# Keys-major attention scores with a separate pass for the maximum

### What does this kernel compute?

```python
D_MODEL, SEQ = 1024, 2048
ATT_HEADS, ATT_KV_HEADS, ATT_DH, ATT_GROUP = 8, 2, 64, 4

def one_block(qblk):
    s = jnp.einsum('bhgqd,bhkd->bhgqk', qblk, kt).astype(jnp.float32) * scale
    p = jax.nn.softmax(s, axis=-1)
    return jnp.einsum('bhgqk,bhkd->bhgqd', p.astype(vt.dtype), vt)

for l in range(DEPTH):
    h = _rmsnorm(x, norm1_w[l])
    u = jnp.einsum('bld,de->ble', h, w_in[l])
    u_q, u_ff, u_fb, u_i, u_g, a_q, a_k, a_v = jnp.split(u, splits, axis=-1)
    o_hg = _hgrn2_group(u_q, u_ff, u_fb, u_i, u_g, lb_all[0, l], lb_all[1, l], hg_norm_w[l])
    o_att = _attention_group(a_q, a_k, a_v, q_norm_w[l], k_norm_w[l], att_norm_w[l])
    mix = jnp.concatenate([o_hg, o_att], axis=-1)
    x = x + jnp.einsum('ble,ed->bld', mix, w_out[l])
    h2 = _rmsnorm(x, norm2_w[l])
    gate, up = jnp.split(jnp.einsum('bld,df->blf', h2, w_gate_up[l]), 2, axis=-1)
    x = x + jnp.einsum('blf,fd->bld', jax.nn.silu(gate) * up, w_down[l])
return _rmsnorm(x, final_norm_w)
```

### What was edited?

The scores are made twice. A first pass (score_for_max) multiplies only the high parts of the queries with the keys, queries on the partitions, and DVE reduces it to the maximum of each query and head. The maximum is put as a 65th row beside the low part of the queries, against a row of -1 beside the high part of the keys. The second pass (score) has the keys on the partitions and four heads of 128 queries as one moving operand of 512 columns, in 32 steps of two key tiles; its exponentials are the moving operand of the products with the values. The transposes of the probabilities are gone. ACT rounds a step's exponentials (128x1024, from SBUF), DVE subtracts the remainder (128x1024, from SBUF), and GpSimd adds up the exponentials over the steps of a group; PE sums them over the partitions with a column of ones. The norms' inverse roots are a power on GpSimd instead of a square root on ACT, the recurrence's norm is one wide multiplication per tile, and the order of the w_out splits and the memory plan are changed to fit. Removed functions that stand in the listing above are left out of the diff.

```diff
-def split_queries(eng, nc, q, t):
-
-    twice = q["rotated"][:, :, :].unsqueeze(2).to_broadcast([P, AH, 2, DH])
+def round_queries(eng, nc, q, t):
+
     at = QUERY_STEPS * t
     eng.wait_ge(q["steps"], at + 7)
     for a in range(2):
         eng.tensor_copy(q["twice"][0][:, :, a, :].bitcast(F32R), q["rotated"][:, :, :]).then_inc(q["steps"], 1)
-    eng.wait_ge(q["steps"], at + 9)
-    eng.tensor_sub(q["twice"][1][:, :, :, :].bitcast(F32R), twice, q["twice"][0][:, :, :, :]).then_inc(q["steps"], 1)
+
+
+def split_queries(eng, nc, q, t):
+
+    eng.wait_ge(q["steps"], QUERY_STEPS * t + 9)
+    eng.tensor_sub(q["twice"][1][:, :, 0, :], q["rotated"][:, :, :], q["twice"][0][:, :, 0, :]).then_inc(q["steps"], 1)
...
+        k_hi_one, q_hi, q_lo_max = mem["k_hi_and_one"], [mem[f"q_turned_hi{s}"] for s in range(3)], [mem[f"q_turned_lo_max{s}"] for s in range(2)]
+        probs = [sb(f"probs{s}", [P, PAIR]) for s in range(4)]
+        probs_hi, probs_lo = ([sb(f"probs_{x}{s}", [P, PAIR], F32R) for s in range(3)] for x in ("hi", "lo"))
+        partial = [sb(f"key_sums{s}", [P, PAIR]) for s in range(2)]
...
+        ps_m = pb("ps_max", 2)
+        ps_s = [pb(f"ps_keys{s}", 2) for s in range(2)]
+        ps_o, ps_x = pb("ps_pv"), pb("ps_x")
...
+            def inverse_root(rstd, mean, squares, width, steps, at):
+
+                cols = squares.shape[1]
+                nc.gpsimd.tensor_scalar(mean, squares, 1.0 / width, EPS, ALU.mult, ALU.add).then_inc(steps, 1)
+                pool.wait_ge(steps, at + 1)
+                nc.gpsimd.tensor_tensor(rstd, mean, o_power[:, 0:cols], ALU.pow).then_inc(steps, 1)
+
+            def add_keys(s):
+
+                n, i = divmod(s, STEPS)
+                if i == 0:
+                    return
+                pool.wait_ge(exp_done, s + 1)
+                if i == 1:
+                    wait_for(pool, x_filled, filled(f"out{n - 2}") if n >= 2 else 0)
+                else:
+                    pool.wait_ge(added, adds(s) - 1)
+                before = probs[(s - 1) % 4] if i == 1 else partial[n % 2]
+                nc.gpsimd.tensor_add(partial[n % 2][:, :], before[:, :], probs[s % 4][:, :]).then_inc(added, 1)
...
+            for s in range(TOTAL):
+                add_keys(s)
+                if s == 7:
+                    pool.wait_ge(x_filled, filled("lo1"))
+                    split_queries(pool, nc, q_prep, 1)
+                if s == 8:
+                    split_w_out(2)
+                if s == 16:
+                    split_w_out(3)
+                if s == 23:
+                    pool.wait_ge(squared, 1)
+                    inverse_root(att_rstd[:, 0:1], att_mean[:, 0:1], att_squares[:, 0:1], AQW, mix_steps, 0)
+                if s == 24:
+                    pool.wait_ge(x_filled, filled("lo3"))
+                    split_w_out(4)
+                if s == 27:
+                    split_w_out(5)
+            pool.wait_ge(squared, 2)
+            inverse_root(att_rstd[:, 1:2], att_mean[:, 1:2], att_squares[:, 1:2], AQW, mix_steps, 2)
...
+            def turn_queries(part, n):
+                t, g = of_group(n)
+                fill(pe, ("hi", "lo")[part] + str(n))
+                pe.wait_ge(q_steps, QUERY_STEPS * t + (9, 10)[part])
+                if part:
+                    pe.wait_ge(max_ready, n + 1)
+                rows = ROWS if part else P
                 for h in range(GROUP):
-                    last = nc.tensor.transpose(ps_x[:, h * P:(h + 1) * P],
-                                               q_twice[part][:, group * GROUP + h, :, :].rearrange("p a c -> p (a c)"),
-                                               const["ident"][:, :])
+                    pair = q_twice[part][:, g * GROUP + h, :, :].rearrange("p a c -> p (a c)")
+                    last = nc.tensor.transpose(ps_x[0:rows, h * P:(h + 1) * P], pair[:, 0:rows], const["ident"][:, :])
                 last.then_inc(x_filled, 1)
 
+            def score_for_max(m):
+
+                n, (h, half) = m // (2 * GROUP), divmod(m % (2 * GROUP), 2)
+                if m % (2 * GROUP) == 0:
+                    pe.wait_ge(x_copied, filled(f"hi{n}"))
+                wait_for(pe, halved, m)
+                for j in range(2):
+                    keys = k_turned[:, n % NG, (2 * half + j) * BANK:(2 * half + j + 1) * BANK]
+                    last = nc.tensor.matmul(ps_m[:, j * BANK:(j + 1) * BANK], q_hi[n % 3][:, h * P:(h + 1) * P], keys, start=True, stop=True)
+                last.then_inc(m_scored, 1)
+
+            def score(s):
+
+                n, i = divmod(s, STEPS)
+                if i == 0:
+                    pe.wait_ge(x_copied, filled(f"lo{n}"))
+                wait_for(pe, exp_done, s - 1)
+                for j in range(2):
+                    keys, out = slice((2 * i + j) * P, (2 * i + j + 1) * P), ps_s[s % 2][:, j * BANK:(j + 1) * BANK]
+                    nc.tensor.matmul(out, k_turned[:, n % NG, keys], q_hi[n % 3][:, :], start=True, stop=False)
+                    last = nc.tensor.matmul(out, k_hi_one[0:ROWS, n % NG, keys], q_lo_max[n % 2][0:ROWS, :], start=False, stop=True)
+                last.then_inc(scored, 1)
+
+            def multiply(s):
+                n, i = divmod(s, STEPS)
+                if i == 0:
+                    wait_for(pe, o_copied, n)
+                pe.wait_ge(lo_ready, s + 1)
+                for j in range(2):
+                    values, cols = v_split[:, 2 * i + j, n % NG, :], slice(j * BANK, (j + 1) * BANK)
+                    nc.tensor.matmul(ps_o[:, :], values, probs_hi[s % 3][:, cols], start=(i == 0 and j == 0), stop=False)
+                    last = nc.tensor.matmul(ps_o[:, :], values, probs_lo[s % 3][:, cols], start=False, stop=(i == STEPS - 1 and j == 1))
+                last.then_inc(multiplied, 1)
+
+            def turn_outputs(n):
+
+                fill(pe, f"out{n}")
+                pe.wait_ge(o_copied, n + 1)
+                pe.wait_ge(added, (STEPS - 1) * (n + 1))
                 for h in range(GROUP):
-                    last = nc.tensor.transpose(ps_x[:, h * P:(h + 1) * P], o_turned[g][:, h * P:(h + 1) * P],
-                                               const["ident"][:, :])
+                    nc.tensor.matmul(ps_x[:, h * DH:(h + 1) * DH], o_turned[n % 2][:, h * P:(h + 1) * P], both_parts[:, :], start=True, stop=True)
+                for h in range(GROUP):
+                    for j in range(2):
+                        cols = slice(j * BANK + h * P, j * BANK + (h + 1) * P)
+                        last = nc.tensor.matmul(ps_x[:, GROUP * DH + h:GROUP * DH + h + 1], partial[n % 2][:, cols], one[:, 0:1],
+                                                start=(j == 0), stop=(j == 1))
                 last.then_inc(x_filled, 1)
...
+            score_for_max(0)
+            output_chunks(pe, [0], False)
+            score_for_max(1)
+            output_chunks(pe, [NCH - 1], True)
+            for m in range(2, LEAD):
+                score_for_max(m)
+            turn_queries(1, 0)
+            pe.wait_ge(ones_ready, 3)
+            pe.wait_ge(parts_ready, 1)
+            pe.wait_ge(k_hi_here, 16)
             for d in range(2):
                 pe.wait_ge(done["states"][d], NCH)
-            score(0, 0)
-            score(0, 1)
-            output_chunks(pe, [0, NCH - 1], True)
-            tiles(body)
...
+            def exponentials(s):
+                act.wait_ge(scored, s + 1)
+                if s >= 4:
+                    act.wait_ge(lo_ready, s - 3)
+                    act.wait_ge(added, adds(s - 4))
+                nc.scalar.activation(probs[s % 4][:, :], ps_s[s % 2][:, :], ACT.Exp, scale=SCALE).then_inc(exp_done, 1)
+
+            def round_hi(s):
+                act.wait_ge(exp_done, s + 1)
+                wait_for(act, multiplied, s - 2)
+                nc.scalar.activation(probs_hi[s % 3][:, :], probs[s % 4][:, :], ACT.Copy).then_inc(hi_ready, 1)
...
+            def half_maximum(m):
+                n, (h, half) = m // (2 * GROUP), divmod(m % (2 * GROUP), 2)
+                dve.wait_ge(m_scored, m + 1)
+                if m % (2 * GROUP) == 0:
+                    wait_for(dve, max_ready, n - 1)
+                nc.vector.tensor_reduce(half_max[n % 2][:, h, half:half + 1], ps_m[:, :], AX.X, ALU.max).then_inc(halved, 1)
+                if m % (2 * GROUP) == 2 * GROUP - 1:
+                    maximum(n)
+
+            def maximum(n):
+
+                t, g = of_group(n)
+                dve.wait_ge(halved, 2 * GROUP * (n + 1))
+                if n >= 2:
+                    dve.wait_ge(x_filled, filled(f"lo{n - 2}"))
+                nc.vector.tensor_max(q_twice[1][:, group_heads(g), 1, 0:1], half_max[n % 2][:, :, 0:1], half_max[n % 2][:, :, 1:2]).then_inc(max_ready, 1)
+
+            def remainder(s):
+                dve.wait_ge(hi_ready, s + 1)
+                wait_for(dve, multiplied, s - 2)
```

(195 more changed lines are left out.)

393 lines of the change are left out of this document (125 added, 268 removed).

### What does the profiler show before the change?

How to read it: one execution, slowest core, us unless ns; L and a number is a source line. 1 busy time by engine, 2 the same in 40 slices (tenths; PEclk the granted TensorE clock), 3 DMA queues, 4 the chain that set the end, 5 groups by cost and what they waited for, 6 DMA issues and landing times.

```text
span 732.2 us, 11414 instructions; the slowest of 8 cores (727.7 to 732.2 us)
## 1 busy us (share of the span) xinstructions
PE 672.4 (92%) x4596; PEld 608.5 (83%) x4596; DVE 417.5 (57%) x615; ACT 386.1 (53%) x568; POOL 299.0 (41%) x160
## 2 busy tenths in 40 slices
PE   5997999999999999877996699998999999999995
PEld 5886999998998989877754587887888999999994
DVE  3656647386776634699815887784464334333334
ACT  3566635566575714756127476775553344333342
POOL 2245303092745614585040400402436555666550
PEclk9898999999999999987899799999999999999998
DMA  7752403345252322430800100101746566666621
GB/s 203 234 212 86 134 21 130 100 163 189 75 192 88 118 90 95 147 134 27 303 2 1 57 1 1 59 1 54 265 119 203 193 186 190 179 195 188 187 87 58
DMA packets 28868, 90.88 MB, mean 124 GB/s; under 512 B 6032, under 2 KB 8208, under 8 KB 27536
## 3 DMA queue, kind: packets, MB, share of 16 engines
q1 hardware_dynamic: 28816, 90.16, 38.3%
HBM read 84.91 MB, written 5.24 MB: 123 GB/s over the span
## 4 chain that ended last, share of the span: by engine, by line
PE 64%; DVE 14%; DMA 8%; ACT 7%; issue 3%; POOL 2%; SPq 0%; DVEq 0%; ACTq 0%; POOLq 0%
PE ps_gu L80 5%; PE ps_gu L82 5%; PE ps_gu L81 5%; DMA w_raw<-in_w_halves 4%; PE ps_pv L1397 3%; PE ps_t L1383 3%; PE ps_value L80 3%; PE ps_value L81 3%; PE ps_value L82 3%; PE ps_y L2032 3%; PE ps_y L2033 3%; PE ps_y L2034 3%; PE ps_gate L80 2%; PE ps_gate L81 2%; PE ps_gate L82 2%
## 5 line engine op out<-in xcount | busy, mean ns | idle before, releaser
L1854 POOL TENSOR_TENSOR gu_lo<-w_chunk,gu_hi 128x1024 fp32r<-128x1024 f32 x44 | 107.5, 2460 | 82.2 <-ACT gu_hi L1865 82.2
L436 POOL TENSOR_TENSOR w_half_lo<-w_raw,w_half_hi 128x1024 fp32r<-128x1024 f32 x29 | 79.3, 2757 | 105.6 <-ACT w_half_hi L523 105.6
L80 PE MATMUL ps_gu<-hT_hi,gu_hi 128*128 128x256 f32 x352 | 99.1, 282 | 0.4 <-POOL gu_lo L1854 0.4
L82 PE MATMUL ps_gu<-hT_hi,gu_lo 128*128 128x256 f32 x352 | 98.8, 281 | 0.0
L81 PE MATMUL ps_gu<-hT_lo,gu_hi 128*128 128x256 f32 x352 | 98.8, 281 | 0.0
L80 PE MATMUL ps_gate<-hT_hi,w_half_hi 128*128 128x256 f32 x320 | 91.8, 287 | 7.3 <-DVE w_half_lo L691 6.3
L82 PE MATMUL ps_gate<-hT_hi,w_half_lo 128*128 128x256 f32 x320 | 91.5, 286 | 0.0
L81 PE MATMUL ps_gate<-hT_lo,w_half_hi 128*128 128x256 f32 x320 | 91.4, 286 | 0.0
L80 PEld LDWEIGHTS ps_gate<-hT_hi,w_half_hi 128*128 128x128 f32 x320 | 62.3, 195 | 8.3 <-issue 6.8
L81 PEld LDWEIGHTS ps_gu<-hT_lo,gu_hi 128*128 128x128 f32 x352 | 67.4, 191 | 0.7
L80 PEld LDWEIGHTS ps_gu<-hT_hi,gu_hi 128*128 128x128 f32 x352 | 66.1, 188 | 1.7 <-issue 1.0
(11 more groups left out here) (267 smaller groups left out, 1777.6 us busy)
## 6 DMA issues: line engine op xcount, KB each, us to landing
w_chunk<-in_w_gate_up SPq DMA_DIRECT2D x44, 512.0 KB, 4.4
w_raw<-in_w_halves SPq DMA_DIRECT2D x36, 512.0 KB, 7.3
w_chunk<-in_w_down SPq DMA_DIRECT2D x22, 512.0 KB, 3.9
x_row<-in_x_slots SPq DMA_DIRECT2D x16, 512.0 KB, 4.2
xT<-in_xT_slots SPq DMA_DIRECT2D x7, 1024.0 KB, 8.5
w_out_raw<-in_w_out SPq DMA_DIRECT2D x8, 512.0 KB, 4.0
w_raw<-in_w_i SPq DMA_DIRECT2D x4, 512.0 KB, 5.8
v_split_scratch<-v_stage SPq DMA_DIRECT2D x8, 256.0 KB, 2.2
```

The lines of the kernel that those rows point to most:

```text
L80: nc.tensor.matmul(out, s_hi(k), m_hi(k), start=(k == 0), stop=False)
L82: last = nc.tensor.matmul(out, s_lo(k), m_hi(k), start=False, stop=(k == steps - 1))
L436: nc.gpsimd.tensor_sub(lo, raw_part(i, steps), f32(hi)).then_inc(lo_pool, 1)
L1854: nc.gpsimd.tensor_sub(lo, raw[i % RING][:, :], f32(hi)).then_inc(lo_pool, 1)
```

### How fast was the old version?

| what | before |
|---|---|
| median of 3 runs | 736.05 us (734.32 to 752.14) |
| profiled execution, own time | 733.95 us |
| its span on the slowest core (7) | 732.2 us |
| PE busy | 672.4 us (92%), 4596 matmuls |
| DVE busy | 417.5 us (57%) |
| ACT busy | 386.1 us (53%) |
| POOL busy | 299.0 us (41%) |
| 400 to 420 us: PE, DVE, ACT, POOL busy of 20 us | 12.26, 17.09, 10.27, 10.42 |
| 460 to 480 us: PE, DVE, ACT, POOL busy of 20 us | 19.87, 16.11, 15.19, 9.55 |

### What happened to the run time?

The kernel now needs 3.9% more time.

| | before | after |
|---|---|---|
| median | 735.04 us (10 runs) | 764.45 us (9 runs) |
| ratio to before | | 1.0386 (95% interval 1.0354 to 1.0418) |
| PE, DVE, ACT, POOL busy | 672.4, 417.5, 386.1, 299.0 | 680.4, 446.0, 368.2, 386.5 |
| matmuls | 4596 | 4356 |
| first half maximum to last product with the values | 139.0 us | 164.5 us |

The kernel is 3.9% slower, 29 us. Nothing is lost ahead of the attention or in the feed-forward net, where a block still takes 8.4 us. Of the 29 us, 28 are in the loop, 4 behind it, and 2 come back at its start.

The account below looks back on a forecast made before the run. It took memory shared by VectorE and GpSimd to bound the loop: 95 + 10 + 14, about 119 us. From a start near 402 the last product falls at 521 instead of 514.5; a shorter tail leaves +5: 741 us, range 716 to 757.

Parts of the forecast that it names:

- this sharing: In the attention loop, VectorE's remainder and GpSimd's additions share SBUF; a VectorE product takes 1.22 us alone, 3.37 beside GpSimd.
- Its price for a pair of an addition and a remainder: In the loop, one GpSimd addition with one VectorE remainder was forecast to cost about 3.4 us.
- the time of the loop: First to last attention step: 95 us for 28 pairs, 10 and 14 for the rest, together about 119 us.
- four steps without an addition: The loop's steps in which GpSimd adds nothing, put at 10 us together.
- four splits of w_out: The w_out splits inside the attention loop, put at some 14 us together.
- The start: Ahead of the loop: eight half maxima at 1.22 us with one buffer put the first step near 402 us.
- the 392 us: In the kernel before, the time given for the first exponentials, where the old attention stretch begins.
- 32 steps of 2.2 us: In the loop, PE's need alone, ScalarE's about the same; the prediction said 32 steps would last some 80 us.
- The tail: Behind the last product with the values: forecast shorter, giving back 1 to 2 us.
- PE alone: PE with its hand-overs bounded the old attention; after the change it would need about 2.2 us per step.
- the transposes' 39.9 us: On PE in the old attention, 256 transposes removed: 39.9 us of records, plus 12.6 us of waiting.
- The rival that it named: VectorE and GpSimd overlap, the loop falls to some 90 us and the kernel to about 712; faster by over 2%: 0.22.

### Why was the prediction wrong?

It forecast 741 us, no change within 2%, with a range up to 757; the change made the kernel 3.9% slower, 764.45 us.

- Main cause: the remainder (what VectorE subtracts for the low part of the exponentials, with two inputs in SBUF) now shares memory with GpSimd's additions and stands behind them in the chain. A remainder takes 1.21 us alone and 2.18 in the mean here. With the 28 additions left out the kernel took 740.7 and 741.1 us, so they cost about 23.5 of the 29.4 us. With as many additions on tiles that nothing reads or waits for, it still took 757.3 and 760.1, so additions that only share the memory cost 16 to 19 us. The prediction named this sharing. Its price for a pair of an addition and a remainder, 3.4 us, was about right: with one step more between scores and product, three additions in a row took 9.83 us, 3.3 each.
- The step that failed: the time of the loop, "28 x 3.4 = 95" for the additions, which with four steps without an addition and four splits of w_out made 119 us. That treats the shared memory as a rate, as if VectorE and GpSimd found work at every moment. From the first exponentials to the last product it took 130.8 us (median). An addition and a rounding start from the same exponentials, so most remainders (24 of 32 on the slowest core) find an addition running, and the product, the next scores, exponentials and rounding come only behind it, with both engines idle part of that time: GpSimd was busy for 98.5 of 133 us. With one step more between scores and product the same 28 additions and 32 remainders took 122.9 us, and the kernel 756.9: 7.9 of the missing 11.8 us are this distance. The other 3.9 fit a term that was too small: the four splits, put at 14 us, held GpSimd for 18.6 on the slowest core, and the split of the second tile's queries, which the sum left out, for 2.3 more.
- The start, forecast for 402 us, came at 406.8 in the median. Half maxima (the maximum over 1024 keys) were counted at VectorE's 1.22 us although one place in PSUM serves both engines. PE's filling comes in turn with it. On the slowest core it took 0.74 us for the first halves and 1.22 from 392.8 us on, where PE had stood still for 1.3 us ahead of each pair and the granted clock had fallen to 0.50, its lower level (393 to 410 us), so a half took 2.54 us. With a second place the half maxima came every 1.14 us, and the kernel took 754.6. And the kernel puts ten halves, not the eight that the prediction counted, ahead of the first step: the last two belong to the next group, and they stand in the chain from 402.9 to 406.8 us, where PE turns the queries only behind them:

```profile
403.06 1.21 PE ps_max L1410 x2
...
404.29 1.24 DVE half_max L1604
...
405.57 1.22 PE ps_max L1410 x2
406.80 0.87 PE ps_x L1399 x4
```

- No run turned the queries ahead of these two halves, so what that would give back is not shown. Of the start in before the prediction was also wrong: the 392 us that it took for the first exponentials are those of the second unit; the first came at 377.7. And 32 steps of 2.2 us are 70 us, not some 80. The forecast uses neither.
- The tail, forecast 1 to 2 us shorter, is 4.3 us longer. At the end of each group PE now adds the parts (0.84 us in the chain) and sums over the partitions (1.73 us), where four transposes had taken 0.44. Behind these products the granted clock fell for some 3 us on four of the eight cores, the slowest among them (0.57 in the mean from 546 to 550 us, 1.00 before and after), though PE had been busy without a gap, 2.6 us of it with these narrow products; their tail is 35.0 to 35.1 us, that of the other four 33.4 to 33.5. In before the clock stayed at 1.00 there. VectorE's product for the second norm starts beside GpSimd's first weight split and takes 2.63 us where it took 0.96 before. This is read from the two traces; no run took it away.
- These three steps add up: 12 us of the loop, 5 of the start and 6 of the tail (4.3 longer instead of 1 to 2 shorter) are about the 23 us between forecast and result.
- Right was that PE alone isn't the bound any more, and that the transposes' 39.9 us and the 12.6 us of waiting ahead of them would not come back as time. Without the additions and with the longer distance the loop is 97.4 us, that of before 95.3: what the transposes gave is used up by the rest of the ring, the group ends, the w_out splits and a lower clock (0.94 against 0.98 in the loop), whose shares were not measured.
- The rival that it named, the two engines overlapping and the kernel at 712 us, is not what happened; with all additions gone it was still 741.

What the experiments gave back isn't to be added up: the start (17 us for the separate pass, 6 to 7 of them by the single place), the additions and the short distance partly hide each other.

### What carries over to other kernels?

When an operand moves from PSUM to SBUF, look at what GpSimd does at that moment. Two instructions that exclude each other and follow from the same event collide in most steps, and the one on the chain waits, even if neither engine is full. A sum of busy times is the bound only where there is enough work in flight between the engines; where none of them is full, try one step more of distance first. Taking work off an engine (here 22 half maxima and 44 products) brings next to nothing (2.4 of 123 us) while the chain runs through a wait that this work doesn't touch. And count what the program order puts ahead of the first step, the work for later groups included.

### What did the runs show of the hardware?

Tiny VectorE operations with two SBUF inputs wait for the rest of a GpSimd addition too: the maximum of two 128x4 tiles takes 168 ns at its shortest and 1090 in the median (min/median/max of the tile in after):

```profile
L1614 DVE TENSOR_TENSOR q_twice_lo<-half_max x4: 168/1090/1243, 403.0 to 491.0; 128x4 f32<-128x4 f32 x4
```

A product with a single moving column isn't free: the 16 that sum the exponentials over the partitions come 0.108 us apart (1.73 / 16), nearly the 0.118 of a product with 256 columns in the kernel before (3.77 us for 32). Each has its own load of 128 stationary columns, 192 ns, which overlaps the next.
